# Attention value products: two 64-column products per key tile instead of one 128-column product

## The edit

The weights of `w_out` are loaded in another order of heads. `values` issues two products per key tile: each has the 64 value columns of its own kv head as the stationary operand and two of the four query heads (256 columns) as the moving one, and they write PSUM partitions 0 to 63 and 64 to 127 of the same bank. `o_hi` and `o_lo` then read 128 x 256 numbers instead of 64 x 512, and fill two whole 128-row tiles of `m_hi` and `m_lo`.

```diff
--- before.py
+++ after.py
@@ -617,7 +617,9 @@
         self.raw = sb("wo_raw", [P, 2, D])
         self.hi, self.lo = (sb(f"wo_{n}", [P, KT, D], F32R) for n in ("hi", "lo"))
         self.fourier = w[0:FW].rearrange("(k v p) n -> k v p n", v=2, p=DH)
-        self.heads = w[FW:].rearrange("(v j p) n -> v j p n", v=NKV, p=DH)
+        self.heads = [
+            [w[FW + (v * GH + 2 * h + i) * DH:FW + (v * GH + 2 * h + i + 1) * DH] for v in range(NKV) for i in range(2)]
+            for h in range(2)]
         self.arrived, self.hi_done, self.lo_done = [sem("wo_in0"), sem("wo_in1")], sem("wo_hi_done"), sem("wo_lo_done")
 
     def load(self, sp, i):
@@ -625,7 +627,7 @@
         if i >= 2:
             sp.wait_ge(self.lo_done, i - 1)
         for half in range(2):
-            source = self.fourier[i, half] if i < FG else self.heads[half, i - FG]
+            source = self.fourier[i, half] if i < FG else self.heads[half][i - FG]
             sp.dma_start(self.raw[half * DH:(half + 1) * DH, i % 2], source).then_inc(self.arrived[i % 2], 16)
 
     def split_hi(self, act, i):
@@ -718,6 +720,9 @@
 
         def rows(kv):
             return slice(kv * DH, (kv + 1) * DH)
+
+        def tiles_for(kv):
+            return slice(FG + 2 * kv, FG + 2 * kv + 2)
 
         def wait(eng, sem_, value):
             if value > 0:
@@ -876,7 +881,7 @@
             def o_hi(b, kv):
                 act.wait_ge(pv_mm, b * NKV + kv + 1)
                 wait(act, mm, 2 * (b - 1))
-                act.activation(m_hi[rows(kv), b % 2, FG:].rearrange("p k n -> p (k n)"), ps[rows(kv), VB], ACT.Copy).then_inc(o_hi_done, 1)
+                act.activation(m_hi[:, b % 2, tiles_for(kv)].rearrange("p k n -> p (k n)"), ps[:, VB, :2 * P], ACT.Copy).then_inc(o_hi_done, 1)
 
             def f_hi(t):
                 act.wait_ge(f_in[t % 2], 16 * (t // 2 + 1))
@@ -959,8 +964,8 @@
 
             def o_lo(b, kv):
                 dve.wait_ge(o_hi_done, b * NKV + kv + 1)
-                half = m_hi[rows(kv), b % 2, FG:].rearrange("p k n -> p (k n)")
-                dve.tensor_tensor(m_lo[rows(kv), b % 2, FG:].rearrange("p k n -> p (k n)"), ps[rows(kv), VB], half.bitcast(F32),
+                half = m_hi[:, b % 2, tiles_for(kv)].rearrange("p k n -> p (k n)")
+                dve.tensor_tensor(m_lo[:, b % 2, tiles_for(kv)].rearrange("p k n -> p (k n)"), ps[:, VB, :2 * P], half.bitcast(F32),
                                   ALU.subtract).then_inc(o_lo_done, 1)
 
             def f_lo(t):
@@ -1067,7 +1072,9 @@
                 wait(pe, o_lo_done, u)
                 for i in range(tiles_of[b]):
                     pe.wait_ge(turn_out, turns["probs", b, kv, i] + 1)
-                    last = pe.matmul(ps[:, VB], v_sb[:, b % 2, i], pt_sb[:, i], start=i == 0, stop=i == tiles_of[b] - 1)
+                    for half in range(2):
+                        last = pe.matmul(ps[rows(half), VB, :2 * P], v_sb[:, b % 2, i, rows(kv)], pt_sb[:, i, half * 2 * P:(half + 1) * 2 * P],
+                                         start=i == 0, stop=i == tiles_of[b] - 1)
                 last.then_inc(pv_mm, 1)
 
             def turn_rows(t, half):
```

## The program it belongs to

```python
# 8 query heads, 2 kv heads (4 query heads each), head_dim 64, blocks of 128 positions,
# each query block looks at its own key block and the one on either side
s = jnp.einsum('bnqkgd,bnjkd->bnkgqj', qb, kb).astype(jnp.float32) * (HEAD_DIM ** -0.5)
s = s + bias                                   # masked outside the window
m = jnp.maximum(jnp.max(s, axis=-1, keepdims=True), sink_l)
p = jnp.exp(s - m)
denom = jnp.sum(p, axis=-1, keepdims=True) + jnp.exp(sink_l - m)
o = jnp.einsum('bnkgqj,bnjkd->bnqkgd', (p / denom).astype(v.dtype), vb)   # the value products
# then: x = x + concat(fourier, o) @ w_out, RMSNorm, router logits, experts
```

## Baseline

| | |
|---|---|
| median of three runs | 3084.01 us |
| the profiled execution's own time | 3088.46 us |
| its span in the profile | 3086.7 us |
| mean granted TensorE clock | 0.951 |
| PE busy | 2788.9 us (90%) |
| PEld (weight loads) busy | 2464.9 us (80%) |
| DVE busy | 1464.1 us (47%) |
| ACT busy | 1209.1 us (39%) |
| value products (L1070), first and last start | 652.1 and 1216.7 us |

### One profiled run, no edit

The page is one execution under the profiler, slowest core; times in us unless marked ns, Lnnn a source line. Parts: engine busy times, 40 slices in busy tenths (PEclk is TensorE's granted clock), DMA queues, the critical chain, the costliest instruction groups (busy, mean ns, idle before and its releaser), DMA issues. The chain is left out here.

```text
span 3086.7 us, 41444 instructions
## 1 busy us (share of the span) xinstructions
PE 2788.9 (90%) x15039; PEld 2464.9 (80%) x15039; DVE 1464.1 (47%) x2859; ACT 1209.1 (39%) x2121; POOL 365.0 (12%) x289
## 2 busy tenths in 40 slices
PE   7999979549999999169999999999999999999980
PEld 5888867537777777169999999999999999999980
DVE  4122164546666665654444454444444544454425
ACT  3122134446555554024334433443334334433325
POOL 0000000012222221011011101110111011101110
PEclk9999989869999999579999999999999999999995
DMA  5121142365444542234445445554545354545437
GB/s 171 72 92 71 50 129 63 130 158 129 128 122 111 134 127 74 98 120 134 160 146 160 146 150 155 151 155 137 169 142 159 134 177 134 161 141 175 131 95 286
DMA packets 238808, 414.83 MB, mean 134 GB/s; under 512 B 11867, under 2 KB 84476, under 8 KB 238732
## 3 DMA queue, kind: packets, MB, share of 16 engines
q1 hardware_dynamic: 213068, 344.57, 34.3%
q0 software_dynamic: 25664, 69.28, 9.4%
HBM read 326.59 MB, written 87.22 MB: 134 GB/s over the span
## 5 line engine op out<-in xcount | busy, mean ns | idle before, releaser
L1176 DVE TENSOR_TENSOR we_lo<-we_raw,we_hi 128x1024 fp32r<-128x1024 f32 x384 | 467.2, 1224 | 603.8 <-ACT we_hi L1171 603.3
L117 PE MATMUL p_psum<-p_xT_hi,we_hi 128*128 128x384 f32 x2048 | 693.0, 338 | 0.0
L119 PE MATMUL p_psum<-p_xT_hi,we_lo 128*128 128x384 f32 x2048 | 685.3, 335 | 0.0
L118 PE MATMUL p_psum<-p_xT_lo,we_hi 128*128 128x384 f32 x2048 | 685.0, 334 | 0.0
L1171 ACT ACTIVATE we_hi<-we_raw 128x1024 fp32r<-128x1024 f32 x384 | 401.2, 1057 | 5.9 <-DMA we_raw<-w_gate 5.8
L118 PEld LDWEIGHTS p_psum<-p_xT_lo,we_hi 128*128 128x128 f32 x2048 | 384.7, 188 | 0.6
L117 PEld LDWEIGHTS p_psum<-p_xT_hi,we_hi 128*128 128x128 f32 x2048 | 384.5, 188 | 0.6
L119 PEld LDWEIGHTS p_psum<-p_xT_hi,we_lo 128*128 128x128 f32 x2048 | 384.4, 188 | 0.0
L117 PE MATMUL p_psum<-we_hi,p_hid_hi 128*128 128x512 f32 x768 | 300.2, 391 | 0.0
L119 PE MATMUL p_psum<-we_hi,p_hid_lo 128*128 128x512 f32 x768 | 299.0, 389 | 0.0
L118 PE MATMUL p_psum<-we_lo,p_hid_hi 128*128 128x512 f32 x768 | 298.8, 389 | 0.0
(11 more groups left out here) (214 smaller groups left out, 4284.8 us busy)
## 6 DMA issues: line engine op xcount, KB each, us to landing
we_raw<-w_gate SPq DMA_DIRECT2D x32, 2048.0 KB, 7.7
we_raw<-w_up SPq DMA_DIRECT2D x32, 2048.0 KB, 7.9
we_raw<-w_down SPq DMA_DIRECT2D x32, 2048.0 KB, 8.1
zT<-p_z SPq DMA_DIRECT2D x54, 256.0 KB, 2.0
p_x<-x POOLq DMA_DIRECT2D x6, 2048.0 KB, 8.1
p_q_raw<-zT SPq DMA_DIRECT2D x48, 256.0 KB, 4.6
p_x<-x SPq DMA_DIRECT2D x24, 512.0 KB, 5.9
h<-p_h SPq DMA_DIRECT2D x24, 512.0 KB, 2.6
```

Of the source, the lines that this page charges most:

```text
L117: pe.matmul(out, lhi, rhi, start=first, stop=False)
L118: pe.matmul(out, lhi, rlo, start=False, stop=False)
L119: return pe.matmul(out, llo, rhi, start=False, stop=last)
L1176: dve.tensor_tensor(self.lo[:, n % self.HL, ks], self.raw[:, n % self.RAW, ks], self.hi[:, n % self.HL, ks].bitcast(F32), ALU.subtract).th ...
```

## On the chip

The edit saved 1.4% of the run time.

The changed kernel takes 3042.23 us (median of 4 runs, 3039.51 to 3043.1) against 3084.36 us before: a ratio of 0.986, 95% interval 0.9848 to 0.9873, so 42.1 us or 1.4% faster.

What follows compares the result with a forecast made beforehand. The prediction took TensorE to set the pace in the stage of the change: 60 us off from overlap, less 10 us for call ends and 15 us for shape changes, left about 35 us, so 3050 us, range 3028 to 3096.

Steps and rivals of the forecast that it cites:

- TensorE sets the end of this stage: Stage of the change: TensorE busy all the time at full clock, VectorE about 65%, ScalarE about 58%.
- The value products take 121 us, one behind the other also in the new shape: Value products: 136 key tiles take 121 us; narrow ones in sequence gain nothing, 0.86 us per key tile against 0.89.
- Two products in different column halves overlap: Value products: a key tile's two products run side by side in the array's column halves, halving the 121 us.
- Halving is worth 60 us, less 10 us for ends at which one half works alone: Value products: overlap takes 60 us off; one half working alone at both call ends costs 0.2 us in 48 calls, 10 us.
- 15 us for emptying the pipeline at the two changes of shape: Both ends of each value-product call: if the pipeline must empty, the 0.16 us overhang is paid twice, 15 us.
- The readers are worth next to nothing: Readers of the value products, 593 and 688 ns: half the columns, but both engines have slack, so worth next to nothing.
- The sum of 35 us: Value products: the gain left from 60 us after 10 us for call ends and 15 us for shape changes.
- The rival, no overlap in float32 and up to 3099 us: Value products: halves don't overlap, products stay at 121 us, drains add 15 us, up to 3099 us; slower given 0.19.

## Review

### Why the prediction was right

The main cause: the two 64-column products of a key tile run side by side in the two column halves of TensorE's array, on a stretch where TensorE sets the pace. With both products sent into the same half, in the same number, shape and order, the kernel took 3096.6 us against 3042.23 us, so the overlap is worth 54.4 us. In that run the two products also sum into the same PSUM numbers; that this isn't what keeps them apart wasn't tried. The 64-column shape in itself costs about 12 us: that same run is 11.8 us above the kernel before, and one 64-column product per key tile, with nothing to pair with, took 3097.88 us against 3084.81, 13.1 us more. By the intervals of the two runs the price is 7 to 16 us. The overlap less the price of the second run, 54.4 less 13.1, is 41.3 us; measured were 42.1. (With the 11.8 us of the first run the sum comes out by itself, as that run's time cancels.)

Step by step:

- **TensorE sets the end of this stage.** Right. It is 100% busy from 800 to 1,000 us before and after, at the full granted clock, so what leaves its queue leaves the total. The time between the starts of the first and the last value product falls from 564.6 us (652.1 to 1216.7) to 520.7 us (651.7 to 1172.4), 43.9 us, so the gain lies in this stage.
- **The value products take 121 us, one behind the other also in the new shape.** Right but for 2 us: the 121 us were taken from a call that follows the router logits (2.66 us), every second call follows a projection and took 2.57 us, and all 48 calls of the kernel before add up to 118.6 us in the trace. A record of 256 columns was estimated at 0.21 us; with both products in one half a three-tile call of twelve took 2.74 us, and at full width 2.67 us, 0.22 us a record. Shorter or narrower products alone bring nothing: 3086.02 us with full-width products split in two.
- **Two products in different column halves overlap.** Right; no row of the kernel before showed it. The first tenth of a microsecond of a call holds two records that last 0.44 us together, where the call with both products in one half holds one. That is also what the Trainium skill (TensorEngine Tiling, Key Properties) says, that tiles can work in parallel, and here it holds for float32 products.
- **Halving is worth 60 us, less 10 us for ends at which one half works alone.** The mis-sized term. There are no such ends: the records of both halves start 5 to 8 ns apart from the first pair to the last, and a three-tile call is six steps, 1.45 us, where one half alone takes 2.74. All 48 calls add up to 67.3 us against 124.9 with one half, 57.6 us less. The kernel got back 54.4 us of them, where the two terms gave 50. The missing 3 us probably lie at the start of the stage, where TensorE is still waiting (busy for 36 of the 50 us from 650 to 700).
- **15 us for emptying the pipeline at the two changes of shape.** About right in size: 11.8 and 13.1 us in the two runs that use the narrow shape without a pair, 0.25 to 0.27 us a call against 0.31 to 0.32. Single starts of the kernel before and of the one with one 64-column product per key tile show where it goes. For a call behind a projection, 0.09 us more pass before its first product (0.33 us after the last projection product against 0.23), the call itself is 0.15 us longer (2.72 against 2.57), and the transposes behind it lose 0.06 us; together 0.30 us, and 0.20 us for a call behind the router logits. That the pipeline empties is not shown: by the modelled ends the products still overhang the next start by 0.07 us, where it was 0.16. The Trainium skill (TensorEngine Tiling, Key Properties) says that a change of tiling mode drains the engine; the delay at both changes agrees with that, the 0.07 us left over don't show a full drain.
- **The readers are worth next to nothing.** Right. ScalarE's copy falls from 593 to 382 ns and VectorE's subtraction from 688 to 416, but the kernel with both products in one half has these short readers and still took 3096.6 us, no less than 3097.88 us with the long ones beyond what the runs scatter.

The sum of 35 us was thus 7 us short, by a term for ends that don't exist and a little too much for the shape; the forecast of 3050 us against 3042.23 is this difference. The rival, no overlap in float32 and up to 3099 us, was priced well: the two runs without a pair took 3096.6 and 3097.88 us. Both lie just above 3096, the upper end of the stated range, which left out the full price of its own rival.

### What to carry to other kernels

Where TensorE is busy throughout and a product needs only 64 of its 128 output partitions, give the idle half other columns of the moving operand: per three key tiles, the pairs of products of 64 stationary columns into the two PSUM halves took 1.45 us where the products of 128 took 2.57 to 2.66. Alternate the halves from product to product (with all products of one half issued ahead of the other's the kernel lost 17.0 of the 42.1 us), and count about 0.25 us for each visit to the narrow shape, so that a visit must be long enough: 48 visits without pairs cost 13.1 us. As a side effect the readers see 128 x 256 instead of 64 x 512 and take 382 and 416 ns instead of 593 and 688; that this pays where ScalarE or VectorE sets the pace is to be expected, but no run here shows it.

### What was not expected of the hardware

TensorE starts matmuls out of program order when they lie in different column halves. With all products of the first half issued ahead of all of the second, a call with four records to a half was paired from its start (1.09 us for eight records, as in the changed kernel's 1.08), and one with six to a half was paired from its third step (1.93 us between starts, against 1.45 alternating and 2.74 without pairs). In all of the 40 longer calls and in six of the eight shorter ones (the other two stand at the start of the stage), the second half's first matmul started when three of the first half hadn't started yet; in the longer calls it did not start while five and while four were left. So in this kernel TensorE reaches past three waiting matmuls, not past four. This rests on calls of two sizes; how far the reach goes with other shapes, and whether matmuls or something that comes with them is what counts, wasn't tried. The kernel signals the end of a call by its last product alone; in all 48 calls, in this order too, that product also held the last start.

The Trainium skill (TensorE: Matmul & The Clock Gate, Part 3, The mechanism) tells of a reorder window of 64 in which weight loads are pulled ahead of matmuls, and of matmuls that start and end strictly in order. The starts in the kernel that issued one half's products ahead of the other's differ from the second statement, and the measurement decides.
